# Five projection chunks of a two-layer transformer as seven quarter products each

### Which function is being tuned?

```python
xn = modulate(rms_norm(h, g_norm_mix[l]), sh1, sc1)
xc = modulate(rms_norm(hc, g_norm_mix[l]), csh1, csc1)
p = xn @ w_in[l]
pc = xc @ (w_in[l][:, :KV_COLS] if last else w_in[l])
ka_c = da_qk_heads(pc[..., OFF_KA:OFF_VA])
kc_c = na_heads(pc[..., OFF_KC:OFF_VC])
vc_c = na_heads(pc[..., OFF_VC:KV_COLS])
qa = apply_axial_rope(da_qk_heads(p[..., OFF_QA:OFF_QC]), cos, sin)
ka = apply_axial_rope(da_qk_heads(p[..., OFF_KA:OFF_VA]), cos, sin)
va = da_v_heads(p[..., OFF_VA:OFF_KC])
y_a = diff_post(diff_attention_latent(qa, ka, va, ka_c, va_c, lam), da_subln_g[l], lam_init)
y_b = spatial_gating(p[..., OFF_ZB:OFF_GATE], sg_ln_g[l], sg_ln_b[l], sg_w[l], sg_b[l])
y_c = neighbourhood_attention(qc, kc, vc, kc_c, vc_c, na_rpb[l], rows)
```

### What was edited?

Two chunks of layer 0 (VC, QC) and three of layer 1 (KA, KC, VC) are computed by seven products of quarters (256 weight columns x 512 inputs x 256 tokens) in place of the 32 matmuls of 512 columns: 56 of 256. VectorE makes the four sums of token quarters once a layer (`sum_tokens`, in the area that the gating rows used) and four sums of weight quarters for each chunk, three of them in place in the loaded slot; ScalarE keeps products 1 and 1+2, and VectorE adds the rest from PSUM. Product 5 waits for the first two weight sums and the token sums, product 6 for the third, product 3 for the fourth. In layer 1, KC takes slot r, so that all of that layer's modulation chunks go through SUMS. The turning of the gating rows moves ahead of QA (layer 0) and into VA (layer 1). The diff, cut:

```diff
+SEVENS = {0: ("VC", "QC"), 1: ("KA", "KC", "VC")}
+SEVEN_ORDER = [(l, name) for l in SEVENS for name in SEVENS[l]]
...
-        n1, n2, n3, n4 = (2, 3, 6, 8) if l == 0 else (1, 1, 4, 6)
-        turn(ada[:n1], (SUMS,))
-        dense(l, ("KA",), (p,))
-        turn(ada[n1:n2], (SUMS,))
-        dense(l, ("QA",), (q,))
-        turn(ada[n2:n3], (SUMS, r, SUMS))
-        dense(l, ("KC",), (p,))
-        turn(ada[n3:n4], (r, SUMS))
-        dense(l, ("VC",), (q,))
-        turn(ada[n4:], (r, SUMS))
-        dense(l, ("QC",), (p,))
+        if l == 0:
+            turn(ada[:2], (SUMS,))
+            dense(l, ("KA",), (p,))
+            turn(ada[2:3], (SUMS,))
+            dense(l, ("QA",), (q,))
+            turn(ada[3:6], (SUMS, r, SUMS))
+            dense(l, ("KC",), (p,))
+            turn(ada[6:8], (r, SUMS))
+            dense(l, ("VC",), (q,))
+            turn(ada[8:10], (r, SUMS))
+            dense(l, ("QC",), (p,))
+            turn(ada[10:], (r, SUMS))
+        else:
+            turn(ada[:1], (SUMS,))
+            dense(l, ("KA", "QA", "KC"), (p, q, r))
+            turn(ada[1:3], (SUMS,))
+            dense(l, ("VC",), (p,))
+            turn(ada[3:5], (SUMS,))
+            dense(l, ("QC",), (q,))
+            turn(ada[5:], (SUMS,))
+            p, q = q, p
...
+    seven_kept, seven_two = [work[:, 4096 + 512 * i:4608 + 512 * i].rearrange("p (a n) -> p a n", a=2) for i in range(2)]
+    seven_third = work[:, 5120:6144].rearrange("p (k n) -> p k n", k=KD // 2)
+    token_sums = work[:, 0:4096].rearrange("p (m k n) -> p m k n", m=4, k=KD // 2)
...
+    def in_quarter(l, name, row, col):
+
+        w = ring[AT["in", l, name][0]][:, :].rearrange("p (k n) -> p k n", k=KD)
+        return w[:, KD // 2 * col:KD // 2 * (col + 1), 2 * P * row:2 * P * (row + 1)]
+
+    def in_loaded(l, name):
+        s, n = AT["in", l, name]
+        return ring_loaded[s], 16 * (n + 1)
+
+    def token_quarter(row, col):
+        return xT[:, KD // 2 * row:KD // 2 * (row + 1), SEQ * col:SEQ * (col + 1)]
+
+    def summed_before(l, name):
+        return 2 * SEVEN_ORDER.index((l, name))
...
+        def seven_chunk(l, name, by_rows=False):
+
+            one, six, seven, five = A[0], V[1], V[2], V[3]
+            n0 = summed_before(l, name)
+
+            def product(m, b, w, x, first=True):
+                pe.wait_ge(b.free, b.fills)
+                for a in range(2):
+                    for k in range(KD // 2):
+                        c = slice(a * P, (a + 1) * P)
+                        left, right = (x[:, k, c], w[:, k, :]) if by_rows else (w[:, k, c], x[:, k, :])
+                        mm = pe.matmul(b.t[:, a * SEQ:(a + 1) * SEQ], left, right, start=(first and a == 0 and k == 0),
+                                       stop=(a == 1 and k == KD // 2 - 1), skip_group_check=True)
+                mm.then_inc(b.full, b.fill())
+                mark["in7", l, name, m], mark["in7_free", l, name, m] = at_bank(b), let_go(b)
+
+            t1, t2, t3, t4 = [token_sums[:, m] for m in range(4)]
+            slot_of(("in", l, name))
+            product(1, one, in_quarter(l, name, 0, 0), token_quarter(0, 0))
+            pe.wait_ge(tokens_summed.sem, 4 * (l + 1))
+            pe.wait_ge(slot_begun.sem, n0 + 2)
+            product(5, five, in_quarter(l, name, 1, 0), t1)
+            pe.wait_ge(slot_ended.sem, n0 + 1)
+            product(6, six, in_quarter(l, name, 0, 0), t2)
+            product(7, seven, seven_third, t3)
+            product(2, one, in_quarter(l, name, 0, 1), token_quarter(1, 0), False)
+            product(4, seven, in_quarter(l, name, 1, 1), t4, False)
+            pe.wait_ge(slot_ended.sem, n0 + 2)
+            product(3, five, in_quarter(l, name, 0, 1), token_quarter(1, 1), False)
+            used(("in", l, name), five)
...
+            def turn_yb(tiles_):
+                for tile in tiles_:
+                    pe.wait_ge(*mark["yb", l, tile])
+                    turn_rows(yb, tile, S)
+                    mark["yb_turned", l, tile] = let_go(S[tile % 2])
+
+            def chunk(name, behind_first=None):
+                if name in SEVENS[l]:
+                    seven_chunk(l, name, name[0] == "V")
+                elif name[0] == "V":
+                    rows_chunk(("in", l, name))
+                else:
+                    columns_chunk(("in", l, name), (NT if name[0] == "K" else nt) * P, behind_first)
+                    mark["columns", l, name] = [let_go(A[0]), let_go(A[1])]
...
+                if l == 1 and tile == NT - 1:
+                    turn_yb(range(nt))
...
-            columns_chunk(("in", l, "KA"), NT * P)
-            columns_chunk(("in", l, "QA"), nt * P)
-            mark["qk", l] = (let_go(A[0]), let_go(A[1]))
-            def turn_yb(tiles_):
-                for tile in tiles_:
-                    pe.wait_ge(*mark["yb", l, tile])
-                    turn_rows(yb, tile, S)
-
-            turn_yb(range(2))
-            columns_chunk(("in", l, "KC"), NT * P, lambda: turn_yb(range(2, nt)))
-            rows_chunk(("in", l, "VC"))
-            columns_chunk(("in", l, "QC"), nt * P)
+            chunk("KA")
+            if l == 0:
+                turn_yb(range(2))
+            chunk("QA", (lambda: turn_yb(range(2, nt))) if l == 0 else None)
+            chunk("KC")
+            chunk("VC")
+            chunk("QC")
+            count_fills("projected", l)
...
+        def seven_chunk(l, name, dst, scale=1.0):
+
+            b = A[0]
+            half = b.t[:, :].rearrange("p (a n) -> p a n", a=2)
+            act.wait_ge(*mark["in7", l, name, 1])
+            nc.scalar.activation(seven_kept, half, ACT.Copy, scale=scale).then_inc(b.free, b.read())
+            act.wait_ge(*mark["in7", l, name, 2])
+            nc.scalar.activation(dst, half, ACT.Copy, scale=scale).then_inc(b.free, b.read())
+
+        def rotary_seven(l, name, dst, turned_):
+
+            seven_chunk(l, name, dst[:, 0:2, 0:SEQ])
+            act.wait_ge(A[0].free, A[0].reads)
+            act.wait_ge(*mark["in7_free", l, name, 4])
+            for to, of in ((0, 32), (32, 0), (64, 96), (96, 64)):
+                ins = nc.scalar.activation(turned_[to:to + 32, :, :], dst[of:of + 32, :, 0:SEQ], ACT.Copy)
+            ins.then_inc(rotated.sem, rotated.up())
...
+            def sum_tokens():
+
+                for tile in range(nt):
+                    dve.wait_ge(*mark["yb_turned", l, tile])
+                for tile in range(NT):
+                    for q in range(2):
+                        dve.wait_ge(*mark["normed", l, tile, q])
+                t1, t2, t3, t4 = [token_sums[:, m] for m in range(4)]
+                step(TT(t1, token_quarter(0, 1), token_quarter(0, 0), ALU.subtract))
+                TT(t3, token_quarter(1, 1), token_quarter(0, 1), ALU.subtract)
+                step(TT(t2, token_quarter(1, 1), t1, ALU.subtract))
+                TT(t4, token_quarter(1, 0), t2, ALU.subtract).then_inc(tokens_summed.sem, tokens_summed.up(4))
+
+            dsts = {"KA": (kaT, 1.0), "KC": (kcT, 1.0), "VC": (vc, 1.0), "QC": (qcT, 0.125)}
+
+            def summed(done, out_, a, b, op):
+                TT(out_, a, b, op).then_inc(done.sem, done.up())
+                dve.wait_ge(done.sem, done.n)
+
+            def first_slot(name):
+
+                at = SEVEN_ORDER.index((l, name))
+                dve.wait_ge(*in_loaded(l, name))
+                if at:
+                    dve.wait_ge(*mark[("in7",) + SEVEN_ORDER[at - 1] + (7,)])
+                a11, a21, a22 = [in_quarter(l, name, r, c) for r, c in ((0, 0), (1, 0), (1, 1))]
+                summed(slot_begun, seven_third, a11, a21, ALU.subtract)
+                summed(slot_begun, a21, a21, a22, ALU.add)
+
+            def second_slot(name):
+
+                dve.wait_ge(*mark["in7", l, name, 1])
+                a11, s1 = in_quarter(l, name, 0, 0), in_quarter(l, name, 1, 0)
+                summed(slot_ended, a11, s1, a11, ALU.subtract)
+
+            def last_slot(name):
+
+                dve.wait_ge(*mark["in7", l, name, 2])
+                a12, s2 = in_quarter(l, name, 0, 1), in_quarter(l, name, 0, 0)
+                summed(slot_ended, a12, a12, s2, ALU.subtract)
+
+            def add_bank(name, m, b, dst, before, scale):
+
+                dve.wait_ge(*mark["in7", l, name, m])
+                src = b.t[:, :].rearrange("p (a n) -> p a n", a=2)
+                STT(out=dst, in0=src, scalar=scale, in1=before, op0=ALU.mult, op1=ALU.add).then_inc(b.free, 1)
+
+            def quarter_of(name, dst, row, col):
+                if name[0] == "V":
+                    return dst[:, 2 * col:2 * col + 2, SEQ * row:SEQ * (row + 1)]
+                return dst[:, 2 * row:2 * row + 2, SEQ * col:SEQ * (col + 1)]
+
+            def six_and_seven(name):
+
+                dst, scale = dsts[name]
+                six, seven, five = V[1:]
+                d22 = quarter_of(name, dst, 1, 1)
+                dve.wait_ge(*mark["in7_free", l, name, 1])
```

(104 more changed lines are left out.)

### Where does the old version spend its time?

The page is one execution under the profiler, slowest core; times in us unless marked ns, Lnnn a source line. Parts: engine busy times, 40 slices in busy tenths (PEclk is TensorE's granted clock), DMA queues, the critical chain, the costliest instruction groups (busy, mean ns, idle before and its releaser), DMA issues.

```text
span 2668.3 us, 31266 instructions
## 1 busy us (share of the span) xinstructions
PE 2471.7 (93%) x12712; PEld 1520.9 (57%) x12712; DVE 845.3 (32%) x1754; ACT 431.2 (16%) x1022; POOL 169.9 (6%) x193
## 2 busy tenths in 40 slices
PE   9999999999987777899999999777879999999998
PEld 4444454445554444445578656444445778887983
DVE  3695454215311111153354231000003233213750
ACT  2121233101000000022133111000001222201110
POOL 0000000000111111100000012111110000000000
PEclk9999999999999999999999999999999999999999
DMA  8465010524999999954523699999996333344441
GB/s 332 168 242 189 32 64 32 189 95 192 416 425 425 426 426 425 413 240 168 241 96 139 241 404 422 423 425 426 425 419 245 134 119 116 121 146 169 159 171 50
DMA packets 63054, 666.53 MB, mean 250 GB/s; under 512 B 13058, under 2 KB 13346, under 8 KB 24400
## 3 DMA queue, kind: packets, MB, share of 16 engines
q1 hardware_dynamic: 48384, 634.68, 58.5%
q0 software_dynamic: 13392, 24.82, 2.5%
q10 hardware_dynamic: 1152, 5.24, 0.5%
HBM read 664.28 MB, written 21.02 MB: 257 GB/s over the span
## 4 chain that ended last, share of the span: by engine, by line
PE 73%; DMA 21%; issue 3%; DVE 1%; ACT 1%; SPq 0%; POOL 0%; DVEq 0%; ACTq 0%; POOLq 0%
DMA ring<-in_w_moe 10%; PE act_bank L772 7%; PE act_bank L759 7%; PE act_bank L893 6%; DMA xT<-in_w_moe 5%; PE act_bank L1336 5%; PE vec_bank L909 4%; PE score_bank L1194 4%; PE vec_bank L1077 4%; PE vec_bank L1206 4%; PE score_bank L893 4%; PE vec_bank L893 3%; DMA heads<-in_w_moe 3%; PE vec_bank L1194 2%; PE act_bank L1345 2%
## 5 line engine op out<-in xcount | busy, mean ns | idle before, releaser
L772 PE MATMUL act_bank<-xT,ring 128*128 128x512 f32 (+1 forms) x512 | 193.6, 539 | 0.0
L2687 DVE TENSOR_TENSOR heads<-work,vec_bank 128x256 f32<-128x256 f32 x64 | 27.0, 421 | 502.6 <-PE vec_bank L1194 502.6
L759 PE MATMUL act_bank<-ring,xT 128*128 128x512 f32 x416 | 182.0, 593 | 0.7 <-issue 0.6
L893 PE MATMUL act_bank<-xT,ring 128*128 128x256 f32 (+1 forms) x576 | 157.8, 427 | 0.4 <-ACT branches L1679 0.4
L772 PEld LDWEIGHTS act_bank<-xT,ring 128*128 128x128 f32 x512 | 97.0, 190 | 94.6 <-issue 91.4
L1206 PE MATMUL vec_bank<-ring,heads 128*64 128x512 f32 x512 | 116.9, 598 | 27.0 <-DMA ring<-in_w_moe 17.4
L1194 PE MATMUL score_bank<-ring,branches 128*64 128x256 f32 x1024 | 121.7, 391 | 21.5 <-issue 13.9
L1194 PE MATMUL vec_bank<-ring,branches 128*64 128x256 f32 x1024 | 117.2, 381 | 24.4 <-DMA ring<-in_w_moe 24.4
L893 PEld LDWEIGHTS act_bank<-xT,ring 128*128 128x128 f32 x576 | 109.2, 190 | 42.5 <-issue 30.5
L759 PEld LDWEIGHTS act_bank<-ring,xT 128*128 128x128 f32 x416 | 78.0, 190 | 95.9 <-issue 95.9
L1336 PE MATMUL act_bank<-xT,ring 128*128 128x256 f32 x576 | 126.6, 380 | 0.6 <-ACT work L2045 0.6
(11 more groups left out here) (477 smaller groups left out, 3407.5 us busy)
## 6 DMA issues: line engine op xcount, KB each, us to landing
ring<-in_w_moe SPq DMA_DIRECT2D x95, 2048.0 KB, 36.7
ring<-in_w_in SPq DMA_DIRECT2D x29, 2048.0 KB, 7.8
ring<-in_w_merge SPq DMA_DIRECT2D x27, 2048.0 KB
branches<-in_w_moe SPq DMA_DIRECT2D x24, 2048.0 KB
heads<-in_w_moe SPq DMA_DIRECT2D x24, 2048.0 KB
ring<-in_w_ada SPq DMA_DIRECT2D x23, 2048.0 KB, 8.3
values<-in_w_moe SPq DMA_DIRECT2D x23, 2048.0 KB
xT<-in_w_moe SPq DMA_DIRECT2D x22, 2048.0 KB
```

Source lines behind the costliest of these rows:

```text
L759: mm = pe.matmul(b.t[:, :], xT[:, k, tile * P:(tile + 1) * P], w[:, k * COLS:(k + 1) * COLS], start=(k == 0), stop=(k == KD - 1))
L772: mm = pe.matmul(b.t[:, 0:n], w[:, k * COLS + f * P:k * COLS + (f + 1) * P], xT[:, k, 0:n], start=(k == 0), stop=(k == KD - 1))
L893: mm = pe.matmul(g.t[:, 0:n], merge_tile(l, i, MERGE_TILES * d + k), xs[:, k, 0:n], start=(k == 0), stop=(k == KD - 1))
L2687: TT(hid[:, b, :], silu_s[:, b, :], V[b].t[:, 0:D_HALF], ALU.mult).then_inc(V[b].free, V[b].read())
```

### How fast was the old version?

| | before |
|---|---|
| time, median of 3 | 2668.58 us (2667.8 to 2668.99) |
| profiled execution, its own time | 2670.11 us |
| its span | 2668.3 us |
| TensorE busy | 2471.7 us, 93% |
| VectorE busy | 845.3 us, 32% |
| ScalarE busy | 431.2 us, 16% |
| granted TensorE clock, mean | 0.992 |
| modulation chunk, issue to landing, median | 8.3 us |

### What was predicted before the run?

The prediction took TensorE to bound both projection stages, with waits for VectorE's sums eating the savings: 2668.6 - 1 (layer 0) + 16 (layer 1) = about 2684 us, range 2672 to 2694.

### What happened to the run time?

Run time went up by 1.1%.

The changed kernel takes 2698.37 us (median of 5, 2696.66 to 2703.47) against 2668.99 for the kernel before on the same chip: 1.011 times as long, 95% interval 1.0097 to 1.0124, so 29.4 us slower. The forecast had the side, 2684 us, but the time lies outside its range of 2672 to 2694.

What follows compares the result with a forecast made beforehand.

Steps and rivals of the forecast that it cites:

- That a quarter product takes 3.45 us and a chunk 24.2: Projections, both layers: seven products take 24.2 us against 27.47 a full chunk; five chunks give back 16.5 us without waits.
- That VectorE is late in layer 0 and holds product 5 of VC for 4.7 us: Layer 0: VectorE's list ends near 207, product 5 is due at 202.6, so it waits some 4.7 us.
- The further slips: Layer 0: later waits of 1 us, leaving a gain of about 1 us of its 6.6.
- That four reload waits in layer 1 make 26 us: Layer 1, KC and VC: TensorE waits 26 us for sums behind reloads against 9.9 saved, so 16 us longer.
- 8, 3, 4, 1 and 10 us: Layer 1 waits: KC's product 6 (8), its product 3 (3), VC's product 5 (4), product 4 (1), product 3 (10).
- the length of a reload: Layer 1's one modulation slot: each chunk takes 7.3 us of load, from 1202.1 to 1209.4, and 4.8 of reading.
- -1 in layer 0 and +16 in layer 1: Changes of kernel time: layer 0 about 1 us shorter, layer 1 16 us longer.
- That nothing behind takes the delay back: After layer 1's projections: attention and expert loads start from TensorE's progress, so the 16 us are not recovered.
- The other side, 2658 us with reloads hidden: Layer 1 reloads stay hidden; only layer 0's 5.8 us of waits stand against 16.5; faster by over 0.2%: chance 0.12.

Runs made afterwards that it cites:

- the kernel with fillers: The changed kernel with matmuls into a free bank put into TensorE's four long waits; 2690.98 us, 1.0077 of the kernel before.

### Why the forecast had the side and missed the size

**The main cause.** In layer 1 the change put all eight late modulation chunks through one ring slot and put the weight sums that TensorE waits for, and the additions that free its banks, behind those chunks in VectorE's list. Each reload holds VectorE for about 8 us, up to 9.7, and the work behind it, though its data are there, is held as well: TensorE waits 11.0, 0.7, 4.65 and 11.2 us. The stage from KA to QC goes from 110.9 to 134.4 us. With the reloads taken away it takes 102.7 us and the kernel 2664.9; with a second slot given back and the sums moved to suit, all work in place, the kernel takes 2670.4, as long as the kernel before. It is not the single slot by itself (alone, in the kernel before, it changes nothing: 1.0001, 0.9992 to 1.0011), nor too much work for VectorE, nor the quarter products. It is the sums behind the reloads.

**That a quarter product takes 3.45 us and a chunk 24.2.** Right: KA, which no sum holds up, takes 24.2 us against 27.47. Five chunks would save 16.5 us.

**That VectorE is late in layer 0 and holds product 5 of VC for 4.7 us.** Right: 5.0 us, and 4.5 to 5.6 in the other profiles without fillers, from the token sums (4.9 us on VectorE) put ahead of the rotary embedding in a list that already had no gap. The further slips were taken as 1 us; three waits of 0.74, 0.63 and 0.77 make 2.1. In the stretch from 190.3 to 263 VectorE is without work for only some 8 us, so there is little room to place the sums better in this layer.

**That four reload waits in layer 1 make 26 us.** The mechanism was right. The terms were 8, 3, 4, 1 and 10 us; measured were 11.0, 0.7, 4.65, 0 and 11.2, together 27.5. That the sums agree so well is in part luck: the reloads were longer than counted, and slow products, of which the forecast has none, delayed TensorE and so shortened its waits.

**The step that failed: the length of a reload.** The forecast took 7.3 us for each, from a chunk read out at 1202.1 to the next at 1209.4. In the trace before, the last block of that chunk starts at 1199.74 and takes 1.28 us, so it was read out at 1201.0, and VectorE's wait stands beside the next block as 8.35 us; the median of these loads was 8.3. In the changed kernel the five reloads between KA and the last product of VC hold VectorE for 7.9, 9.7, 7.9, 8.1 and 8.1 us, 41.7 in all (41.6 in the second profile), where five of 7.3 make 36.5. They follow one another in the chain that ends the stage, so these 5.2 us lengthen it in full. The forecast's 26 us of waits put the last product of VC at 108.9 us after KA's start (82.9 us of products ahead of it and the waits); it came at 115.2. Why one of the five took 9.7 us, and 9.2 in the second profile, stays open: with the same order of loads it took 7.9 in the kernel with fillers. The Trainium skill (DMA: Bandwidth & Descriptors, section "Anatomy of one DMA") fits a transfer with 2 us plus its bytes at 436 GB/s, for the path issued by GpSimd; for 2 MB that gives an estimate of 6.8 us, and the ring's loads, from SyncE's queue, took about 1 us more.

**The second step that failed: a wait was taken to cost only its length.** No term stood for the clock. Behind each long wait TensorE runs at half clock for some us: 2.4, 1.6 and 1.65 us more for the products behind the waits of layer 1, 1.5 for those behind that of layer 0, 7.1 us in all, with a granted clock of 0.50 between 1270 and 1280. Not all of it lengthens the kernel, since in layer 1 TensorE soon waits for VectorE again, and most of what it would gain goes into that wait: matmuls put into the waits brought those products back to 3.7 us and shortened what follows the first long wait by 1.9 us in layer 1 and 1.3 in layer 0. The Trainium skill (TensorE: Matmul & The Clock Gate, section "What's actually happening") says that the clock has two levels, full when the engine is busy and half when it is idle; the trace agrees, with 1.00 in the running stretches and 0.50 at the end of the long wait.

**The sum.** Forecast were -1 in layer 0 and +16 in layer 1; measured by the stages were +2.8 (+3.9 in a second profile) and +24.4. Of the 8.4 us missing in layer 1, 5.2 are the reloads and some 2 the clock; of the 3.8 in layer 0, 1.5 are the clock and some 1.5 waits a little longer than counted. Most of the rest is 0.17 us that each wait costs beyond the idle time shown: a product lasts 3.62 us by its row, but the next starts 3.45 us after it when nothing holds it. By the stages the loss is 27.2 us; the times gave 29.4 (interval 25.9 to 33.1) and, when the changed kernel was run again, 26.7.

**That nothing behind takes the delay back.** Right: from the end of QC in layer 1 to the end of the program the kernel before takes 1346.2 us (1322.09 to 2668.3) and the changed one 1347.6 and, in its second profile, 1345.8.

**The other side, 2658 us with reloads hidden.** It did not come about, but its premise was tried: with the reloads taken away the kernel took 0.9978 (0.9969 to 0.9988) of the time of the kernel before, about 6 us less, where 10.7 were reckoned. Layer 0 lost 2.8 us in that run where it was to gain 0.8, and layer 1 gained 7.3 in place of 9.9; that would leave 4.5 us, within the interval.

### What carries over to other kernels?

When an engine with a fixed list gets new work that another engine waits for, look not at its busy share (VectorE had 32%) but at what stands ahead of the new work in the list, and at the loads that those items wait for: a wait that was free becomes a wait of the critical engine. Taking a second buffer away cost nothing here as long as only slack stood behind it, so count the two edits together. Once several reloads follow one another in the chain, read the price of one from the wait that the trace prints beside it: 1 us too little in each was the largest error here. And a wait on TensorE has slow matmuls behind it, here 1.5 to 2.9 us for each wait of 2.2 to 11 us; they count in full only where TensorE does not wait for the other engine again.

### What did the runs show of the hardware?

A short wait is enough for slow matmuls: after 2.20 us without work (the second slot given back) a product took 5.41 us, and after 2.55 us (with fillers) again 5.41, where 3.62 is the rule; after waits of 0.6 to 1.75 us none was slow. The 2.20 us wait thus cost 4.0. In it the granted clock was still 1.00 when the product began at 1262.15; it was 0.50 from 1263 to 1266, when TensorE was busy again, and 1.00 from 1267. After the 10.99 us wait the clock was 0.50 from before the product began until 1280, and the next product was not slow.

A load of 1 MB issued by GpSimd at 41 to 42 us, while SyncE's 2 MB loads fill the DMA engines, landed 8.6 us after its issue in one execution and 12.4 in another. ScalarE, which needed it, started 4.5 us later (54.4 in place of 49.9), and so did all behind it.
